# Page numbers of a paged key/value cache: four per register load instead of one

**Profiler page.** The page is one execution under the profiler, slowest core; times in us unless marked ns, Lnnn a source line. Parts: engine busy times, 40 slices in busy tenths (PEclk is TensorE's granted clock), DMA queues, the critical chain, the costliest instruction groups (busy, mean ns, idle before and its releaser), DMA issues. The chain is left out here.

```text
span 1278.1 us, 17736 instructions
## 1 busy us (share of the span) xinstructions
PE 1100.9 (86%) x6099; PEld 885.6 (69%) x6099; DVE 818.4 (64%) x1034; ACT 550.0 (43%) x671; POOL 285.4 (22%) x207
## 2 busy tenths in 40 slices
PE   0699999679819978898887999769999999999995
PEld 0588999669616654555654888557888888888883
DVE  0660199929685455555563433578888888988881
ACT  1321322123272242333344221037778777877772
POOL 3120222200160000000000000001554455444532
PEclk9999999889857667879996999959999999999997
DMA  5210111110110235555526421178999999966642
GB/s 146 88 35 17 50 50 36 48 43 10 31 35 4 60 95 174 167 156 154 162 68 218 185 99 66 58 307 337 374 319 320 390 389 390 314 209 197 191 104 34
DMA packets 96783, 195.85 MB, mean 153 GB/s; under 512 B 18507, under 2 KB 72112, under 8 KB 84412
## 3 DMA queue, kind: packets, MB, share of 16 engines
q1 hardware_dynamic: 86284, 162.81, 36.4%
q0 software_dynamic: 7776, 27.99, 8.5%
q10 hardware_dynamic: 2656, 4.19, 1.0%
HBM read 209.12 MB, written 23.89 MB: 182 GB/s over the span
## 5 line engine op out<-in xcount | busy, mean ns | idle before, releaser
L2176 PE MATMUL ps<-low,hgT_hi 128*128 128x512 f32 x352 | 140.1, 398 | 0.0
L202 PE MATMUL ps<-hT_hi,wz_hi 128*128 128x352 f32 x384 | 126.7, 330 | 0.0
L202 PE MATMUL ps<-hT_hi,wz_lo 128*128 128x352 f32 x384 | 125.0, 326 | 0.0
L202 PE MATMUL ps<-hT_lo,wz_hi 128*128 128x352 f32 x384 | 124.6, 325 | 0.0
L2094 DVE TENSOR_TENSOR low<-wg,wg_hi 128x2048 fp32r<-128x2048 f32 x44 | 100.6, 2287 | 10.0 <-PE ps L2177 9.0
L2113 DVE TENSOR_TENSOR low<-wd,wd_hi 128x2048 fp32r<-128x2048 f32 x44 | 100.1, 2286 | 1.1 <-ACT wd_hi L2027 1.1
L1981 POOL DMA_INDIRECT out_y_rows<-yo,scol x22 | 55.7, 2531 | 199.2 <-ACT yo L2044 170.4
L2104 DVE TENSOR_TENSOR low<-wu,wu_hi 128x2048 fp32r<-128x2048 f32 x44 | 98.7, 2284 | 0.0
L379 ACT COPY Z<-ps 128x352 f32<-128x352 f32 x48 | 21.8, 453 | 169.9 <-PE ps L202 169.9
L459 DVE SCALAR_TENSOR_TENSOR Z<-Z,tapT 128x1023 f32<-128x1023 f32 (+29 forms) x60 | 89.9, 1540 | 2.3
L1553 POOL DMA_DIRECT2D normed_rows<-h x9 | 4.9, 544 | 374.9 <-DVE h L1616 374.9
(11 more groups left out here) (439 smaller groups left out, 2561.2 us busy)
## 6 DMA issues: line engine op xcount, KB each, us to landing
wg<-in_exp_w_gate SPq DMA_DIRECT2D x44, 1024.0 KB
wu<-in_exp_w_up SPq DMA_DIRECT2D x44, 1024.0 KB
wd<-in_exp_w_down SPq DMA_DIRECT2D x44, 1024.0 KB
kpg<-in_cache_k SPq DMA_DIRECT2D x128, 128.0 KB, 2.0
vpg<-in_cache_v SPq DMA_DIRECT2D x128, 128.0 KB, 2.4
wz<-in_w_in SPq DMA_DIRECT2D x16, 512.0 KB, 4.3
out_y_rows<-x SPq DMA_DIRECT2D x9, 512.0 KB, 2.6
x<-in_x_prompt SPq DMA_DIRECT2D x8, 512.0 KB, 12.0
```

Of the source, the lines that this page charges most:

```text
L202: i = e.matmul(out, a, b, start=(k == n == 0), stop=(k == len(pairs) - 1 and n == 2))
L2176: e.matmul(ps[:, 2 * b + n, :], hgT_hi[:, k, :], low(b, c)[:, k - c * KC // 2, :], start=False, stop=False)
```

**Timings so far.**

| what | stretch, us | value |
|---|---|---|
| PE busy, whole span | 0 to 1278.1 | 1100.9 us (86%) |
| PE busy, in the middle of the stage | 480 to 640 | 137.96 us of 160 (eight windows of 20 us) |
| PE waiting for key or value pages | 455 to 670 | 3.9 us, 2 times, longest 2.7 us |
| granted TensorE clock | 487 to 490 / 493 to 499 / 502 to 508 | 1.00 / 0.50 / 1.00 |
| granted TensorE clock | 517 to 532 | 1.00 |
| granted TensorE clock | 538 to 541 / 544 to 553 / 556 to 559 | 0.99 / 0.50 / 1.00 |

**Computes.**

```python
h = rms_norm(x, norm1_g); z = h @ w_in                 # one projection, split among four head groups
...
k_past = cache_k[page_table].reshape(8, 2048, 4, 64)   # page_table: 8 x 16, int32
v_past = cache_v[page_table].reshape(8, 2048, 4, 64)
s = q @ k_all.T * 64**-0.5 + cq - c_all                # c: running sum of log-forget values
o_fox = softmax(where(mask, s, -inf)) @ v_all
...
x = x + concat(o_gla, o_fox, o_conv, o_pool) @ w_out
x = x + hier_moe(rms_norm(x, norm2_g))                 # 2 of 16 experts for each token
```

**Modification.** The page numbers of the four pages of a key buffer are read by one call, into four registers, ahead of the four transfers; the bounds are the same. The waits and the transfers, and the order of the transfers, stay.

```diff
                 def load_k(b):
                     for j in range(NQ):
+                        k = b * NPG + QG * j
+                        _, four = nc.values_load_multi_w_load_instructions(m.pages[0:1, k:k + QG], engines=(mybir.EngineType.SP,),
+                                                                           min_val=0, max_val=POOLPG - 1)
+                        pages.extend(four)
                         for g in range(QG):
-                            k = b * NPG + QG * j + g
-                            pages.append(e.value_load(m.pages[0:1, k:k + 1], min_val=0, max_val=POOLPG - 1))
                             if g == 0 and b:
                                 e.wait_ge(k_tr, NQ * b + j - 3)
                             e.dma_start(kpg[:, j, g, :].unsqueeze(1),
-                                        m.cache_k[0, ds(pages[k], 1)].rearrange("a t h d -> t a (h d)")).then_inc(k_in[j], 16)
+                                        m.cache_k[0, ds(pages[k + g], 1)].rearrange("a t h d -> t a (h d)")).then_inc(k_in[j], 16)
```

**After the run.** The kernel now needs 1.0% less time.

The changed kernel takes 1260.49 us (median of four runs, 1257.82 to 1264.32), beside 1274.3 us for the kernel before in the same comparison: ratio 0.9896, 95% interval 0.9872 to 0.992. Later comparisons ran the kernel before 26, 8 and 13 times, with medians of 1272.24, 1271.59 and 1271.77 us, so the gain is 11 to 14 us. The profiled span fell from 1278.1 to 1256.1 us. That difference of 22.0 us is too large: the profile of before is longer than each of those 26 executions (spans of 1265.8 to 1275.5 us), and the profile of the changed kernel is of the fastest of its four runs (1257.82 us).

What follows compares the result with a forecast made beforehand. TensorE was taken to bound the attention stage, with SyncE's queue just behind it in the first half. Waits of 3.9 us plus about 5.5 us of clock gave 9.4 us saved, to about 1264 us, between 1256 and 1273.

Steps and rivals of the forecast that it cites:

- nothing changes late in the stage: Attention stage behind 645 us: no change, since the last values wait for the previous sample's product, not for page numbers.
- 4 to 5 us per sample: SyncE's queue: 0.3 to 0.45 us saved for each load removed, 12 times per sample.
- About 21 us per sample: SyncE's queue: issuing a sample's keys and values takes about 21 us in place of 26.
- nearly all of the queue's saving was off the path: Attention stage: TensorE seldom waits for pages, so only the two waits for values, 1.2 and 2.7 us, are on the path.
- the term of the queue: First half of the attention stage: values arrive in time, so TensorE's two waits vanish, giving back 3.9 us.
- The clock term: TensorE behind the two waits: full clock saves up to 11 us, half kept by VectorE's chain and waits; about 5.5 us.
- The strongest way to a slower kernel: Attention stage: shifted idle moments cause a later 15 us low-clock stretch, costing about 7 us, to 1280 us; slower by over 0.5%: 0.05.

**Why the prediction was right, and where its sum was not.**

**The main cause.** In the first half of the attention stage the page transfers came from SyncE's queue too slowly. TensorE has little work per sample there: with the change the value products of samples 0 to 3 follow each other after 20.7, 24.0 and 25.2 us. The queue of before needed 26.2 us for the 32 transfers of a sample, so the first two steps took 26.4 and 26.8 us. (The third took 32.1 us in the profile of before; there the low clock behind a wait set the pace, and no product waited at its end.) The change brings the queue's round to 22.0 to 23.4 us. With two unused page numbers loaded for each group of four, the round is 26.1 us again and the kernel takes 1271.74 us, as before (ratio 1.0007, 0.9987 to 1.0027). With single loads and no bounds checks the round is 21.1 to 23.0 us and it takes 1261.95 us (ratio 0.9922), nearly the time of the change. So what counts is the pace of the queue, whatever makes it.

**Where it acts.** The prediction said that the first half alone is limited by the queue and that nothing changes late in the stage. Right: with loads of four for samples 0 to 3 alone the kernel takes 1263.27 us (0.9928), for samples 4 to 7 alone 1272.88 us (1.0005). In the second half the value products follow each other after 27 to 34 us with no wait for pages, which is longer than even the old round; only the last step is shorter, 18 to 20 us, and ahead of the last values the queue issues no keys and loads no page numbers.

**What the queue saves.** "4 to 5 us per sample": measured 4.4 us on the keys (17.0 to 12.56 us) and 2.8 to 4.0 us on the round. "About 21 us per sample" came out as 22.0 to 23.4 us. It was rightly assumed that the bounds checks stay; a load of four numbers costs 298 ns against 268 ns for one.

**The total.** 1264 us was forecast and 1260.49 us measured, inside the range of 1256 to 1273 us. A gain of 9.4 us was forecast, 11 to 14 us were measured. That the total came so near is in part luck, since the split behind it, which follows, was off.

**The step that failed** is the split of the gain into 3.9 us of waits for values and about 5.5 us of clock behind them. The prediction held that nearly all of the queue's saving was off the path: it took the waits in the trace of before for the whole price of the late queue, and the low clock for a price on top. But while products are locked to the queue, a low clock and a wait stand in for each other. Before, the step from the value product of sample 0 to that of sample 1 had half its length at 1.2 GHz (mean granted clock 0.74), showed no wait at its end, and took 26.4 us. Yet it was no faster than the queue: the issue of the last page ended at 513.86 us, 2.0 us before the product started, and 2.0 us is the shortest time from issue to landing in that trace. In the kernel with the two unused loads, the same step had a wait of 4.61 us, little low clock ahead of it, and took 25.3 us; the next two ran mostly at the full clock, had waits of 1.68 and 1.05 us, and took 26.5 and 26.4 us. The price is the difference between the queue's round and TensorE's own time for the sample. From before to the changed kernel it is 30.0 - 28.7, 26.4 - 20.7 and 26.8 - 24.0 us up to the value product of sample 2, together 9.8 us, of which the waits show 3.9 us. From the kernel with the unused loads to the changed one it is 25.3 - 20.7, 26.5 - 24.0 and 26.4 - 25.2 us, together 8.3 us; there the clock was mostly full and the waits, 7.3 us for values and 0.8 us for keys, show nearly all of it. So the term of the queue was mis-sized: 3.9 us was put down for what is 8 to 10 us, as far as single profiles can tell.

**The clock term**, 5.5 us in the prediction, is seen in the traces, but it can only add time where the queue doesn't set the pace afterwards. A delay of fourteen unused loads ahead of one sample's value transfers made TensorE wait 3.06 us. For 12 us it then ran at 1.2 GHz, and the two steps around this wait were 6.9 us longer than with a delay of eight loads, which made no wait: 3.1 us for the wait and 3.8 us for the clock. The medians, 1267.14 and 1262.64 us, lie only 4.5 us apart and the intervals of their ratios overlap, so the size of this term is not settled. In the profile of before the last of the waits, 2.68 us, had such a stretch too: the next product came 32.1 us later, not 25.2 us. This accounts for most of why the two profiles lie 22.0 us apart and the medians only 11 to 14 us: in the two other kernels with a queue of the old pace, the first half took 109.2 and 109.0 us, not 115.3 us, and the profiled execution of before was longer than all 26 later ones. "TensorE: Matmul & The Clock Gate" of the Trainium skill says in "What's actually happening" that the throttled state is the default and that activity releases it; the fall behind a wait and the return under steady work agree with it. But waits of 1.68 and 1.05 us left the clock at 1.00, while it fell behind one of 1.20 us in the profile of before. So not every wait has this price, and the length of the wait alone does not say which has.

**The other side.** The strongest way to a slower kernel was a new stretch of low clock later in the stage. The second half took 119.2 us after and 122.0 us before; across all eight profiles it lies between 119.2 and 123.9 us and follows no property of the queue.

"DMA: Bandwidth & Descriptors" of the Trainium skill, under "Issuing engines are not separate DMA queues", calls the time to start a transfer usually small relative to the transfer itself. For one page that is true, with 0.49 us of issue against 2.0 to 2.4 us to landing; but 32 issues and 16 page numbers one after the other made 26.2 us here, and that was the limit over a round, not the DMA engines, which were busy for 0.51 to 0.57 of the time between 478 and 560 us before. While values were being issued their share did reach 0.8 to 0.9, so there may be less to gain there; no run tried that.

**What to carry to other kernels.**

Where a queue issues many small transfers with addresses from a table, add up its round (loads, checks and issues) and hold it against the consumer's own time for the same data, stretch by stretch; the shown waits can understate the price, since a slow clock hides part of a late queue (3.9 us of waits here for nearly 10 us). Read several table entries in one load, or drop checks that the data makes needless: either brought the round from 26 us to 21 to 23 us. Spend it where the consumer is short of work, as the second half of this stage gained nothing.

**What the runs showed of the hardware.**

- A load of four numbers from SBUF into registers costs SyncE 298 ns, one number 268 ns. The bounds check of each number takes 152 and 18 ns as two operations, and leaving it out shortened each key page by 0.29 us (17.0 to 12.4 us for 16). A checked load whose value is not used cost 0.55 us (fourteen of them put the value transfers off by 7.7 us, eight by 4.4 us).
- TensorE's clock fell during or right behind the waits for values of 1.20, 1.54, 2.68, 3.06, 3.50 and 4.61 us, and stayed down for about 3.5 us of work (the one of 1.54 us), 5 us (4.61 us) and 10 to 12 us (the others); with waits of 1.05 and 1.68 us it did not fall.
- The same first half of the stage took 98.7, 101.5, 101.3 and 101.2 us in four kernels whose queue was never late by more than 0.2 us. Stretches at 1.2 GHz behind short waits for VectorE and ScalarE, in different places in each run, are what is left of the difference; their cause was not pursued.
